# Delta rule in 64 by 64 blocks on quarter tiles, at 1.2 times the pace of the attention

## The chip, the cores and the metric

One core of one Trainium2 chip. The time is that of the device for one execution of the program, in microseconds; each value shown is one run.

## What is computed

Two layers of a decoder trunk over 256 tokens of width 1024, all in fp32. Each layer mixes tokens with three parallel branches, gates each branch, projects, and then runs a mixture of experts. The change touches one branch, the gated delta rule in chunks of 64 tokens (4 heads, 128 wide, 4 chunks):

```python
kk = jnp.einsum('bhnid,bhnjd->bhnij', k, k)
lower = jnp.where(strict, bt * kk * decay, 0.0)
sol = lax.linalg.triangular_solve(lower, rhs, left_side=True, lower=True, unit_diagonal=True)
u, w = sol[..., :DV], sol[..., DV:]
...
v_new = u_i - jnp.einsum('bhck,bhkv->bhcv', w_i, state)
o_i = jnp.einsum('bhck,bhkv->bhcv', qd_i, state) + jnp.einsum('bhcs,bhsv->bhcv', a_i, v_new)
state = state * gl_i[..., None, None] + jnp.einsum('bhck,bhcv->bhkv', kd_i, v_new)
```

The result is normalised per head (RMS) and multiplied by a gate. The other two branches are softmax attentions with 8 heads each.

## The kernel before, in words

Every engine has its own instruction stream, written out by hand. For the token mixing all of them walk through one list of steps, MIX, which `interleaved` (L164) weaves from three sequences: the delta rule (29 groups of steps), the attention (S: scores, PT: transposes of the probabilities, OP: product with the values; 16 heads in all) and the 24 products `gate0` to `gate23`, each 256 tokens by 128 columns in three passes (L641, L652, L656) over weights that ACT (L1140) and DVE (L1488) split into a high and a low part. A step owns one of eight PSUM banks, taken round robin; `arrived` waits until PE has filled it, `landed` until it has been read. From each sequence an even share goes into each of 29 turns, so that a gate (about 2.9 us of PE) or an attention step stands between a step of the delta rule and the next that needs it.

A pair of chunks (128 tokens) is one 128 by 128 block per head, in which the two 64 by 64 blocks off the diagonal are zero; t = 0, 1 counts the pairs. The steps of the delta rule:

- gn (norms of q and k, L804), gcc (cumulated decays, L810), gcb and gbt (decay and beta along rows, L817), kk and kq (products of k with k and q, L824). DVE makes the decay matrix DEC (L1634, L1638), ACT its exponential (L1293), POOL sets its upper triangle (L1944); DVE multiplies (L1646, L1652), and L1658 and L1659 make the first block inverse Y.
- tk, tv: k and v turned to tokens (transposes, L591); tx: Y turned into X.
- For levels 2 to 32 the inverse is doubled in place: t1 = CT X (L842; CT is LT under the level's mask, made by POOL at L1961, one level at a time), copied by ACT (L1298), then xd = Y T1 and yd = T1 Y (L852), which DVE subtracts from X and Y (L1683).
- wt (L860), then the scan over four chunks: vn (L874 and L876), ot (the output, L889 and L890) and su (the state, L896). DVE scales and adds the state (L1693, L1699).
- gr0, gr1: sums of squares of the output over a head by a matrix of ones (L901), after which ACT takes logarithm and exponential (L1313, L1316) and DVE scales (L1711, L1713).

In each of gcb, gbt, kk, kq, tx, t1, xd, yd and wt a group is 4 matmuls of 128 by 128 by 128, one a head:

```python
for h in range(GH):
    p = 4 * t + h
    a, b = (Y, T1) if name[0] == "x" else (T1, Y)
    mm = pe.matmul(o[:, h * P:(h + 1) * P], a[:, p, :], b[:, p, :], start=True, stop=True)
```

An fp32 matmul is two instructions in the trace. Other lines that the text names: L780 and L781 are the scores S, L797 and L799 OP, L1586 the probabilities, L1245 the high part of a branch's input, L970 in the experts a product of 64 output columns with 2 moving ones.

The order of MIX around the change (one turn between bars):

```
gn0-3 | gcc S0 gate0 | gcb0-1 S1 gate1 | gbt0-1 gate2 | kk0-1 S2 gate3 | kq0-1 S3 PT0 | tk0-1 gate4 | tv0-1 S4 PT1 gate5 | tx0-1 S5 OP0 PT2 gate6 | t1_2 gate7 | xd_2 yd_2 S6 PT3 gate8 | t1_4 S7 OP1 PT4 | xd_4 yd_4 gate9 | ... | ot3 PT15 gate22 | gate23 gr0 gr1 OP7
```

After MIX the branches' projections follow (br0 to br2), then the output projection and the experts.

## Time and profile before

| what | value |
|---|---|
| runs | 1246.57, 1239.50, 1241.94 us; median 1241.94 |
| profiled execution | 1243.9 us, its span 1242.0 us |
| mean granted TensorE clock | 0.958 of 2.4 GHz |
| PE busy | 1152.0 us (93%) |
| DVE, ACT, POOL busy | 534.3, 407.7, 65.8 us |
| DMA | 291.63 MB, mean 235 GB/s |
| steps of MIX, layer 0 | 143.28 to 309.29 us |
| steps of MIX, layer 1 | 757.37 to about 921 us |

The profile is of one execution. PE is TensorE's matmul, PEld its weight loads, which overlap matmuls; a matmul's end is modelled, so that the cost of one in a stream is read from start to start. In square brackets stands the idle time of the engine before an instruction and what ended it.

### The profile page before, as it was taken

The page shows a single profiled execution, that of the slowest core. Times are in us where ns is not written, and L with a number is a line of the kernel's source. Part 1 is how long each engine was busy: PE and PEld are TensorE (multiplying, and loading weights), DVE is VectorE, ACT ScalarE, POOL GpSimd, SP SyncE. Part 2 cuts the span into 40 slices and gives each one's busy share as a digit, 9 for nine tenths or more (in the row PEclk, how much of TensorE's full clock was granted, in tenths as well). Part 3 has the DMA queues.
Part 4 walks back from the last instruction along what each step waited for, and adds up shares of the span by engine and source line. Part 5 has one row for each costly group of instructions (what it writes and reads, how often), then busy time and mean ns, then how long its engine had stood idle before and what let it go on. Part 6 is the DMA issues. An engine that isn't in the chain of part 4 may idle for free.

```text
span 1242.0 us, 17237 instructions
## 1 busy us (share of the span) xinstructions
PE 1152.0 (93%) x7154; PEld 819.8 (66%) x7154; DVE 534.3 (43%) x1039; ACT 407.7 (33%) x748; POOL 65.8 (5%) x32
## 2 busy tenths in 40 slices
PE   5999989999896999999879999899998969999995
PEld 5998689988854444444379976899888444444442
DVE  3572685533935111111256627855448441111114
ACT  3445544433712111111234446444354121111111
POOL 0000052000100000000000001420001000000000
PEclk9999999988996999999979998999999969999998
DMA  7541511211677799999924423211144959999993
GB/s 264 203 139 43 203 69 69 69 69 69 218 312 316 291 426 427 429 425 426 415 79 160 154 85 136 69 69 69 69 170 140 402 205 415 428 427 427 430 428 150
DMA packets 62355, 291.63 MB, mean 235 GB/s; under 512 B 3741, under 2 KB 6085, under 8 KB 41285
## 3 DMA queue, kind: packets, MB, share of 16 engines
q1 hardware_dynamic: 61701, 286.32, 57.9%
q10 hardware_dynamic: 576, 4.19, 0.8%
q8 instruction: 59, 0.97, 0.3%
q14 instruction: 19, 0.16, 0.0%
HBM read 289.45 MB, written 1.05 MB: 234 GB/s over the span
## 4 chain that ended last, share of the span: by engine, by line
PE 84%; DVE 6%; ACT 3%; DMA 3%; issue 2%; POOL 1%; SPq 0%; POOLq 0%; DVEq 0%; ACTq 0%
PE bank L1006 17%; PE bank L641 9%; PE bank L652 9%; PE bank L656 9%; PE bank L1043 8%; PE bank L585 6%; PE bank L591 4%; DMA W<-in_w_in 3%; PE bank L852 3%; PE bank L954 2%; PE bank L842 1%; PE bank L955 1%; PE bank L982 1%; PE bank L781 1%; ACT w_hi L1140 1%
## 5 line engine op out<-in xcount | busy, mean ns | idle before, releaser
L656 PE MATMUL bank<-xh,W_lo 128*128 128x256 f32 (+1 forms) x1056 | 152.2, 283 | 0.0
L656 PEld LDWEIGHTS bank<-xh,W_lo 128*128 128x128 f32 (+1 forms) x1056 | 136.7, 188 | 1.0
L1006 PE MATMUL bank<-gdn_body,mv 128*64 128x512 f32 x384 | 126.2, 593 | 1.7 <-DVE mv L1867 0.8
L1488 DVE TENSOR_TENSOR W_lo<-W,hi_front 128x1024 fp32r<-128x1024 f32 x62 | 74.2, 1223 | 81.4 <-ACT hi_front L1140 81.0
L1488 DVE TENSOR_TENSOR W_lo<-W,w_hi 128x1024 fp32r<-128x1024 f32 (+3 forms) x102 | 97.8, 975 | 18.9 <-ACT w_hi L1140 17.6
L641 PE MATMUL bank<-xh,w_hi 128*128 128x256 f32 (+2 forms) x624 | 98.5, 296 | 3.0 <-ACT w_hi L1140 3.0
L1006 PE MATMUL bank<-W,mv 128*64 128x512 f32 x288 | 97.8, 592 | 0.0
L652 PE MATMUL bank<-xl,w_hi 128*128 128x256 f32 (+2 forms) x624 | 93.1, 286 | 3.5 <-POOL xl L1975 3.5
L1859 DVE SCALAR_TENSOR_TENSOR zs<-bank,slot_w,zs 128x512 f32<-128x512 f32 x16 | 12.0, 751 | 180.3 <-PE bank L1006 180.3
L641 PEld LDWEIGHTS bank<-xh,w_hi 128*128 128x128 f32 (+2 forms) x624 | 83.0, 189 | 5.9 <-issue 4.2
L1140 ACT ACTIVATE w_hi<-W 128x1024 fp32r<-128x1024 f32 (+3 forms) x102 | 80.4, 804 | 18.1 <-PE bank L652 18.1
L652 PEld LDWEIGHTS bank<-xl,w_hi 128*128 128x128 f32 (+2 forms) x624 | 81.8, 187 | 5.3 <-POOL xl L1975 4.3
L1006 PEld LDWEIGHTS bank<-gdn_body,mv 128*64 128x64 f32 x384 | 40.5, 137 | 59.0 <-issue 56.9
L1006 PE MATMUL bank<-gate_lo,mv 128*64 128x512 f32 x160 | 70.4, 593 | 0.0
L641 PE MATMUL bank<-xh,hi_front 128*128 128x256 f32 x432 | 62.6, 289 | 5.6 <-ACT hi_front L1140 4.9
L1140 ACT ACTIVATE hi_front<-W 128x1024 fp32r<-128x1024 f32 x62 | 61.8, 1050 | 8.0 <-DMA W<-in_w_in 8.0
L1873 DVE TENSOR_TENSOR oe_lo<-bank,oe_hi 128x512 fp32r<-128x512 f32 x32 | 22.0, 691 | 96.3 <-ACT oe_hi L1402 96.3
L652 PE MATMUL bank<-xl,hi_front 128*128 128x256 f32 x432 | 61.8, 287 | 0.0
L641 PEld LDWEIGHTS bank<-xh,hi_front 128*128 128x128 f32 x432 | 57.1, 196 | 6.5 <-issue 6.3
L1006 PEld LDWEIGHTS bank<-W,mv 128*64 128x64 f32 x288 | 31.1, 137 | 45.7 <-issue 45.7
L585 PE MATMUL bank<-W,mqk 128*128 128x512 f32 x128 | 55.8, 594 | 3.2 <-DVE mqk L1735 3.2
L652 PEld LDWEIGHTS bank<-xl,hi_front 128*128 128x128 f32 x432 | 56.8, 194 | 0.0
(296 smaller groups left out, 1844.9 us busy)
## 6 DMA issues: line engine op xcount, KB each, us to landing
W<-in_w_in SPq DMA_DIRECT2D x22, 2048.0 KB, 7.8
gdn_body<-in_w_gate SPq DMA_DIRECT2D x12, 2048.0 KB, 15.2
gdn_body<-in_w_up SPq DMA_DIRECT2D x12, 2048.0 KB, 18.2
W<-in_w_down SPq DMA_DIRECT2D x12, 2048.0 KB, 21.8
gdn_body<-in_w_down SPq DMA_DIRECT2D x12, 2048.0 KB, 20.4
W<-in_w_gate SPq DMA_DIRECT2D x10, 2048.0 KB, 18.4
W<-in_w_up SPq DMA_DIRECT2D x8, 2048.0 KB, 18.3
W<-in_w_branch SPq DMA_DIRECT2D x6, 2048.0 KB, 8.4
```

The lines of the kernel that those rows point to most:

```text
L585: mm = pe.matmul(o, a, b, start=i == 0, stop=i == len(pairs) - 1)
L591: mm = pe.transpose(o, src, ident)
L641: mm = pe.matmul(o, hi[:, k, :], a_hi[:, k, :], start=k == 0, stop=False)
L652: mm = pe.matmul(o, hi[:, k, :], a_lo[:, k, :], start=False, stop=False)
L656: mm = pe.matmul(o, lo[:, k, :], a_hi[:, k, :], start=False, stop=k == w_rows(j) - 1)
L852: mm = pe.matmul(o[:, h * P:(h + 1) * P], a[:, p, :], b[:, p, :], start=True, stop=True)
L954: pe.matmul(o[:, :], G[:, t, :], xt_hi[:, t, c], start=t == 0, stop=False)
L1006: mm = pe.matmul(o[CAP * odd:CAP * odd + CAP, :], xgT[:, k, CAP * odd:CAP * odd + CAP], w[odd][:, k, :], start=k == 0, stop=k == DK - 1)
L1043: mm = pe.matmul(o[r:r + CAP, :], hT_pair[:, k * P + r:k * P + r + CAP], w[odd][:, k, 512 * half:512 * half + 512], start=k == 0, stop=k == 3)
L1140: act.activation(hi_half(i), piece_of_w(i), ACT.Copy).then_inc(ev["hi_made"], 1)
L1488: dve.tensor_tensor(lo_half(i), piece_of_w(i), hi_half(i).bitcast(F32), ALU.subtract).then_inc(ev["lo_made"], 1)
L1873: dve.tensor_tensor(oe_lo[:, part], o[:, :], oe_hi[:, part].bitcast(F32), ALU.subtract)\
```

## The change

Only the 64 by 64 blocks on the diagonal are kept: tile p = 4t + h holds both chunks of a head's pair, the first on partitions 0 to 63, the second on 64 to 127, with 64 columns. `blocks` computes all 16 of them into one bank, so a step of both pairs is one group (gcb, gbt, kk, kq, tx, t1, xd, yd). T1, X, Y, LT, DEC, AT and CT are half as wide; CT has a buffer for each level, so POOL makes all five behind kk. The mask of the decay is added by DVE before the exponential. The scan computes u for all chunks ahead (uu), has the output in token order (oq from the state, oa from v_new), and the norm's sums come from DVE; tg turns the output back. The gate's sequence goes by (j / n) to the power 1.25, that of the delta rule by 1.2 j / n. The new order:

```
gn0-3 | gcc S0 | gcb S1 gate0 | gbt gate1 | kk kq S2 | tk0-1 S3 PT0 gate2 | tv0-1 gate3 | tx S4 PT1 | t1_2 S5 OP0 PT2 gate4 | xd_2 yd_2 t1_4 gate5 | xd_4 yd_4 S6 PT3 gate6 | t1_8 S7 OP1 PT4 | xd_8 yd_8 gate7 | t1_16 S8 PT5 gate8 | xd_16 yd_16 t1_32 S9 OP2 PT6 gate9 | yd_32 S10 PT7 gate10 | wt gate11 | uu0-1 S11 OP3 PT8 gate12 | su0 S12 PT9 gate13 | vn1 su1 gate14 | oq0 oa0 S13 OP4 PT10 gate15 | vn2 S14 PT11 | su2 gate16 | vn3 S15 OP5 PT12 gate17 | oq1 oa1 tg0 PT13 gate18 | gate19 | OP6 PT14 gate20 | PT15 gate21 | OP7 gate22 gate23
```

Its core, with the code of the engines' steps:

```diff
     c[:, C_TRI:C_TRI + P] = i <= j
+    ri, rj = i % GC, np.arange(GC)[None, :]
     for n, s in enumerate(LEVELS):
-        c[:, C_LVL + P * n:C_LVL + P * n + P] = (i // (2 * s) == j // (2 * s)) & (i % (2 * s) < s) & (j % (2 * s) >= s)
+        c[:, C_LVL + GC * n:C_LVL + GC * n + GC] = (ri // (2 * s) == rj // (2 * s)) & (ri % (2 * s) < s) & (rj % (2 * s) >= s)
...
-    groups = [["gn0", "gn1", "gn2", "gn3"], ["gcc"], ["gcb0", "gcb1"], ["gbt0", "gbt1"], ["kk0", "kk1"],
-              ["kq0", "kq1"], ["tk0", "tk1"], ["tv0", "tv1"], ["tx0", "tx1"]]
+    groups = [["gn0", "gn1", "gn2", "gn3"], ["gcc"], ["gcb"], ["gbt"], ["kk"], ["kq"], ["tk0", "tk1"], ["tv0", "tv1"], ["tx"]]
     for s in LEVELS[1:]:
-        groups.append([f"t1_{s}_0", f"t1_{s}_1"])
-        groups.append(([f"xd_{s}_0", f"xd_{s}_1"] if s < LEVELS[-1] else []) + [f"yd_{s}_0", f"yd_{s}_1"])
-    groups.append(["wt0", "wt1"])
-    for n in range(4):
-        groups.append([f"vn{n}"])
-        groups.append([f"ot{n}"] + ([f"su{n}"] if n < 3 else []))
-    groups.append(["gr0", "gr1"])
+        groups.append([f"t1_{s}"])
+        groups.append(([f"xd_{s}"] if s < LEVELS[-1] else []) + [f"yd_{s}"])
+    groups += [["wt0", "wt1"], ["uu0", "uu1"], ["su0"], ["vn1"], ["su1"], ["oq0", "oa0"], ["vn2"], ["su2"], ["vn3"], ["oq1", "oa1"]]
     att = []
     for a in range(2 * H + PT_LAG + 1):
         step = []
...
     gates = [[f"gate{c}"] for c in range(24)]
     out = []
     n = max(len(groups), len(att), len(gates))
-    late = []
     for i in range(n):
         for seq in (groups, att, gates):
-            for step in seq[i * len(seq) // n:(i + 1) * len(seq) // n]:
-                if seq is gates and int(step[0][4:]) >= 16 and f"yd_{LEVELS[-1]}_1" not in out:
-                    late.append(step)
-                else:
-                    while late and seq is gates:
-                        out += late.pop(0)
-                    out += step
-    assert not late
-    out.remove("gate23")
-    out.insert(out.index("gr0"), "gate23")
+            lo, hi = [int(len(seq) * min((j / n) ** 1.25 if seq is gates else 1.2 * j / n if seq is groups else j / n, 1.0) + 1e-9)
+                      for j in (i, i + 1)]
+            for step in seq[lo:hi]:
+                out += step
+    out.insert(out.index("oa1") + 1, "tg0")
     return out
...
-BACK = [f"br{n}_{j}" for n in range(NB) for j in range(4)] + ["wo0_0", "wo1_0", "wo0_1", "xb0", "xb1", "wo1_1", "rt", "xb2", "xb3", "rp"]
+BACK = ["br0_0", "br0_1", "tg1", "br0_2", "br0_3"] + [f"br{n}_{j}" for n in range(1, NB) for j in range(4)] + ["wo0_0", "wo1_0", "wo0_1", "xb0", "xb1", "wo1_1", "rt", "xb2", "xb3", "rp"]
...
+    def blocks(o, operands):
+        for p in range(8):
+            for r in (0, GC):
+                a, b = operands(p, slice(r, r + GC))
+                mm = pe.matmul(o[r:r + GC, p * GC:(p + 1) * GC], a, b, start=True, stop=True)
+        return mm
...
+        if name == "wt1":
+            return
...
+            for p in range(8):
+                for r in (0, GC):
+                    tok = slice(p // 4 * P + r, p // 4 * P + r + GC)
+                    k = cv[:, 4 + p % 4, tok]
+                    mm = pe.matmul(o[r:r + GC, p * GC:(p + 1) * GC], k, k if name == "kk" else cv[:, p % 4, tok],
+                                   start=True, stop=True)
...
+        elif name == "tx":
+            pe.wait_ge(ev["y_first"], since("y_first") + 1)
+            mm = blocks(o, lambda p, c: (Y[c, p, :], ident[c, c]))
+        elif name.startswith("t1_"):
+            n = LEVELS.index(int(name[3:]))
+            pe.wait_ge(ev["ct_ready"], since("ct_ready") + n)
+            landed(pe, "tx" if n == 1 else f"xd_{LEVELS[n - 1]}")
+            mm = blocks(o, lambda p, c: (CT[n][c, p, :], X[c, p, :]))
+        elif name[:3] in ("xd_", "yd_"):
+            n = LEVELS.index(int(name[3:]))
+            landed(pe, f"t1_{name[3:]}")
+            if n > 1:
+                landed(pe, f"yd_{LEVELS[n - 1]}")
+            a, b = (Y, T1) if name[0] == "x" else (T1, Y)
+            mm = blocks(o, lambda p, c: (a[c, p, :], b[c, p, :]))
+        elif name == "wt0":
+            landed(pe, f"yd_{LEVELS[-1]}")
+            landed(pe, "tk1")
+            landed(pe, "tk0")
+            o2 = claim(pe, "wt1")
+            for p in range(8):
+                for b, r in ((o, 0), (o2, GC)):
+                    mm = pe.matmul(b[:, p * GC:(p + 1) * GC], RK[r:r + GC, p, :], Y[r:r + GC, p, :], start=True, stop=True)
+                    if p == 7:
+                        mm.then_inc(full("wt1" if r else "wt0"), 1)
+            return
+        elif name.startswith("uu"):
...
+            landed(pe, "tv0")
+            landed(pe, "tv1")
...
+                for r in (0, GC):
+                    mm = pe.matmul(o[r:r + GC, h * P:(h + 1) * P], Y[r:r + GC, 4 * t + h, :], RV[r:r + GC, 4 * t + h, :],
+                                   start=True, stop=True)
+        elif name.startswith("su"):
+            n = int(name[2:])
+            t, r = n // 2, GC * (n % 2)
+            landed(pe, f"vn{n}" if n else "uu0")
...
+                mm = pe.matmul(o[:, h * P:(h + 1) * P], KD[r:r + GC, 4 * t + h, :], U[r:r + GC, t, h * P:(h + 1) * P],
+                               start=True, stop=True)
+        elif name.startswith("vn"):
+            n = int(name[2:])
+            t, r = n // 2, GC * (n % 2)
+            landed(pe, f"wt{n % 2}")
+            landed(pe, f"su{n - 1}")
...
+                mm = pe.matmul(o[r:r + GC, h * P:(h + 1) * P], WT[:, n % 2, p * GC:(p + 1) * GC], state[n - 1][:, h, :],
+                               start=True, stop=True)
+        elif name.startswith("oq"):
...
+            landed(pe, f"su{2 * t}")
+            if t:
+                landed(pe, "su1")
...
+                for r in (0, GC):
+                    n = 2 * t + r // GC
+                    if n:
+                        mm = pe.matmul(o[r:r + GC, h * P:(h + 1) * P], cv[:, h, n * GC:(n + 1) * GC], state[n - 1][:, h, :],
+                                       start=True, stop=True)
+        elif name.startswith("oa"):
+            t = int(name[2:])
+            landed(pe, "kq")
+            landed(pe, f"uu{t}")
+            landed(pe, f"vn{2 * t + 1}")
+            if t:
+                landed(pe, "vn2")
...
+                for r in (0, GC):
+                    mm = pe.matmul(o[r:r + GC, h * P:(h + 1) * P], AT[r:r + GC, 4 * t + h, :],
+                                   U[r:r + GC, t, h * P:(h + 1) * P], start=True, stop=True)
+        elif name.startswith("tg"):
+            t = int(name[2:])
+            pe.wait_ge(ev["on_ready"], since("on_ready") + (t + 1))
...
+                mm = turn(o[:, h * P:(h + 1) * P], o_tok[:, t, h * P:(h + 1) * P])
...
+            act.activation(g_last, g_last, ACT.Exp)
...
+            act.wait_ge(ev["decay_diff"], since("decay_diff") + 1)
+            act.activation(DEC, DEC, ACT.Exp).then_inc(ev["decay_exp"], 1)
+        elif name == "tx" or name.startswith("t1_"):
...
+            o = arrived(act, name)
+            act.activation(U[:, int(name[2:]), :], o[:, :], ACT.Copy).then_inc(free(name), 1)
+        elif name.startswith("oq"):
...
+            r = 0 if t else GC
...
+            for h in range(GH):
+                ins = act.activation(o_dec[r:P, t, h * P:(h + 1) * P], o[r:P, h * P:(h + 1) * P], ACT.Copy,
+                                     scale=tex[r:P, 1, t, h:h + 1])
+            ins.then_inc(free(name), 1)
+        elif name == "vn3":
+            output_rstd(0)
+    def output_rstd(t):
+        act.wait_ge(ev["osq_ready"], since("osq_ready") + (t + 1))
+        part = ossq[:, 4 * t:4 * t + 4]
+        link(act.activation(part, part, ACT.Ln, scale=1.0 / P, bias=eps))
+        act.activation(part, part, ACT.Exp, scale=-0.5).then_inc(ev["orstd_ready"], 1)
...
+    output_rstd(1)
+    output_hi(0)
+    make_hi(*range(PIECE[J_BR, 0], PIECE[J_BR, 4 * P]))
...
+            dve.tensor_tensor(DEC.rearrange("p (t h) c -> p t h c", t=TT), o[:, :].rearrange("p (t h c) -> p t h c", t=TT, h=4),
+                              gcc[:, :, 0:4].unsqueeze(3).broadcast_to([P, TT, 4, GC]), ALU.subtract).then_inc(free(name), 1)
+            landed(dve, name)
+            dve.tensor_tensor(DEC, DEC, masks8(cst[:, C_NEG:C_NEG + GC]), ALU.add).then_inc(ev["decay_diff"], 1)
+            dve.wait_ge(ev["tok_exp"], since("tok_exp") + 1)
+            link(dve.tensor_tensor(tex[:, 3, :, :], tex[:, 1, :, :], small[:, 4, :, 4:8], ALU.mult))
+        elif name == "gbt":
+            dve.wait_ge(ev["decay_exp"], since("decay_exp") + 1)
...
+            dve.tensor_tensor(LT, halves(o[:, :], 8), DEC, ALU.mult).then_inc(free(name), 1)
+        elif name == "kk":
+            landed(dve, "gbt")
...
+            dve.tensor_tensor(LT, halves(o[:, :], 8), LT, ALU.mult).then_inc(free(name), 1)
+            landed(dve, "kk")
+            link(dve.tensor_tensor(T1, LT, masks8(level(0)), ALU.mult))
+            for r in (0, GC):
+                ins = dve.tensor_tensor(Y[r:r + GC], ident[r:r + GC, r:r + GC].unsqueeze(1).broadcast_to([GC, 8, GC]),
+                                        T1[r:r + GC], ALU.subtract)
+            ins.then_inc(ev["y_first"], 1)
+        elif name == "kq":
...
+            dve.tensor_tensor(AT, halves(o[:, :], 8), DEC, ALU.mult).then_inc(free(name), 1)
...
+            if name == "xd_2":
+                landed(dve, "tx")
+            dve.tensor_tensor(dst, dst, halves(o[:, :], 8), ALU.subtract).then_inc(free(name), 1)
+        elif name.startswith("su"):
...
+            if n == 0:
+                dve.tensor_copy(state[0], halves(o[:, :], 4)).then_inc(free(name), 1)
+            else:
+                dve.tensor_tensor(state[n], state[n], halves(o[:, :], 4), ALU.add).then_inc(free(name), 1)
+        elif name.startswith("vn"):
+            n = int(name[2:])
+            t, r = n // 2, GC * (n % 2)
+            if n < 3:
+                landed(dve, f"su{n - 1}")
+                link(dve.tensor_tensor(state[n], state[n - 1], rows4(g_last[:, 4 * (n - 1):4 * n]), ALU.mult))
+            landed(dve, f"uu{t}")
...
+            dve.tensor_tensor(U[r:r + GC, t, :], U[r:r + GC, t, :], o[r:r + GC, :], ALU.subtract).then_inc(free(name), 1)
+            if n == 3:
+                output_scale(0)
+        elif name.startswith("oa"):
+            t = int(name[2:])
+            r = 0 if t else GC
+            landed(dve, f"oq{t}")
+            o = arrived(dve, name)
+            if t == 0:
+                dve.tensor_copy(o_tok[0:GC, 0, :], o[0:GC, :])
+            dve.tensor_tensor(o_tok[r:P, t, :], o[r:P, :], o_dec[r:P, t, :], ALU.add).then_inc(free(name), 1)
+            landed(dve, name)
+            link(dve.tensor_tensor(o_sq, o_tok[:, t, :], o_tok[:, t, :], ALU.mult))
+            dve.tensor_reduce(ossq[:, 4 * t:4 * t + 4], o_sq.rearrange("p (h c) -> p h c", c=P), AX.X, ALU.add)\
+               .then_inc(ev["osq_ready"], 1)
+        elif name.startswith("tg"):
+            output_gate(int(name[2:]))
+    def output_scale(t):
+        dve.wait_ge(ev["orstd_ready"], since("orstd_ready") + (t + 1))
+        part = halves(o_tok[:, t, :], 4)
+        dve.tensor_tensor(part, part, rows4(ossq[:, 4 * t:4 * t + 4]), ALU.mult).then_inc(ev["on_ready"], 1)
+    def output_gate(t):
+        tok = slice(t * P, (t + 1) * P)
+        o = arrived(dve, f"tg{t}")
+        dve.scalar_tensor_tensor(oT[1][:, :, tok], halves(o[:, :], 4), pc[:, R_ON:R_ON + 1], zs[:, :, tok],
+                                 ALU.mult, ALU.mult).then_inc(free(f"tg{t}"), 1)
...
+    output_scale(1)
+    dve.wait_ge(ev["oh_made"], since("oh_made") + 1)
+    dve.tensor_tensor(branch_halves(0)[1], oT[0][:, :, :], branch_halves(0)[0].bitcast(F32), ALU.subtract)\
+       .then_inc(ev["o_mla_lo"], 1)
+    make_lo(*range(PIECE[J_BR, 0], PIECE[J_BR, 4 * P]))
...
+            if n == 0 and i == 2:
+                output_gate(1)
...
-    pool.tensor_tensor(DEC[:, :, :], DEC[:, :, :], tri_bd.unsqueeze(1).broadcast_to([P, 8, P]), ALU.mult)\
-        .then_inc(ev["decay_ready"], 1)
-    pool.wait_ge(ev["decay_ready"], since("decay_ready") + 1)
     landed(pool, "fF")
     pool.tensor_copy(fq[64:80, :, :], fe[64:80, 0, :].unsqueeze(1).broadcast_to([16, H, T])).then_inc(ev["fext_ready"], 1)
...
-    landed(pool, "kk0")
-    landed(pool, "kk1")
+    landed(pool, "kk")
     for n in range(1, len(LEVELS)):
-        if n > 1:
-            arrived(pool, f"t1_{LEVELS[n - 1]}_1")
-        pool.tensor_tensor(CT[:, :, :], LT, level(n).unsqueeze(1).broadcast_to([P, 8, P]), ALU.mult)\
-            .then_inc(ev["ct_ready"], 1)
-        if n == 1:
-            arrived(pool, "kq1")
-            landed(pool, "gcb0")
-            landed(pool, "gcb1")
-            for t in range(TT):
-                q = cv[:, 0:4, t * P:(t + 1) * P]
-                ins = pool.tensor_tensor(q, q, EGC[:, 4 * t:4 * t + 4, :], ALU.mult)
-            ins.then_inc(ev["qd_ready"], 1)
+        pool.tensor_tensor(CT[n], LT, level(n).unsqueeze(1).broadcast_to([P, 8, GC]), ALU.mult).then_inc(ev["ct_ready"], 1)
     for n in (1, 2):
         pool.wait_ge(ev["oh_made"], since("oh_made") + (n + 1))
```

## Rows read from the trace of the kernel before

**Rows 1.** The page, part 4, the chain that ended last: shares of the span by engine.

```profile
PE 84%; DVE 6%; ACT 3%; DMA 3%; issue 2%; POOL 1%; SPq 0%; POOLq 0%; DVEq 0%; ACTq 0%
```

**Rows 2.** Windows view: stretch, us, busy PE PEld DVE ACT POOL, PEclk, DMA share, GB/s.

```profile
143.28:309.29 166.01, 162.24 (x1237) 149.45 (x1237) 92.19 (x196) 72.22 (x163) 26.59 (x11) 0.95 0.21 73
...
757.37:921.00 163.63, 160.40 (x1237) 146.75 (x1237) 91.76 (x196) 72.50 (x163) 26.58 (x11) 0.96 0.21 75
```

**Rows 3.** Timeline of PE, layer 0 (start us, us, instructions): full-width blocks.

```profile
193.52 3.73 PE L852 MATMUL bank<-gdn_mem 128*128 128x128 f32 x32
197.09 0.39 PE L780 MATMUL bank<-mqk 96*128 96x128 f32 x2
```

**Rows 4.** Groups by form, PE, 141 to 349 us: busy, mean ns.

```profile
L852 PE MATMUL bank<-gdn_mem 128*128 128x128 f32 x144 | 16.9, 275 | 0.0
L842 PE MATMUL bank<-gdn_mem 128*128 128x128 f32 x80 | 9.7, 275 | 0.0
```

**Rows 5.** Timeline of PE, layer 0: scores (L781) and 64-column products (L797, L799).

```profile
179.57 0.60 PE L781 MATMUL bank<-mqk 96*128 96x256 f32 x2
180.01 0.49 PE L591 MATMUL bank<-cst,sm 128*128 128x128 f32 x3
...
184.29 0.60 PE L781 MATMUL bank<-mqk 96*128 96x256 f32 x2
184.82 0.65 PE L797 MATMUL bank<-pt,mv 128*64 128x256 f32 x4
185.30 0.39 PE L799 MATMUL bank<-pt,mv 128*64 128x128 f32 x4
```

**Rows 6.** Timeline, and group by form, of the narrow products of the experts (L970).

```profile
444.90 0.41 PE L970 MATMUL bank<-comb_pair,onehot 128*64 128x2 f32 x8
...
L970 PE MATMUL bank<-comb_pair,onehot 128*64 128x2 f32 x128 | 6.5, 203 | 0.0
```

**Rows 7.** Timeline of PE, layer 0: steps of the scan over chunks.

```profile
257.13 1.10 PE L890 MATMUL bank<-gdn_mem,mqk 64*128 64x64 f32 x8
258.07 1.11 PE L896 MATMUL bank<-mqk,gdn_mem 64*128 64x128 f32 x8
259.11 0.49 PE L780 MATMUL bank<-fqk 80*128 80x128 f32 x2
...
263.13 0.43 PE L874 MATMUL bank<-gdn_mem 128*64 128x128 f32 x2
...
265.02 1.22 PE L641 MATMUL bank<-xh,w_hi 128*128 128x256 f32 x8
...
267.99 0.33 PE L889 MATMUL bank<-gdn_mem,mqk 128*128 128x64 f32 x2
268.25 0.43 PE L890 MATMUL bank<-gdn_mem,mqk 64*128 64x64 f32 x2
268.61 0.43 PE L889 MATMUL bank<-gdn_mem,mqk 128*128 128x64 f32 x2
...
270.70 1.11 PE L896 MATMUL bank<-mqk,gdn_mem 64*128 64x128 f32 x8
...
306.67 1.88 PE L901 MATMUL bank<-gdn_mem,cst 128*128 128x512 f32 x4
```

**Rows 8.** Timelines of DVE, POOL and PE, layer 0, ahead of the first wait of PE.

```profile
163.99 2.87 DVE L1658 TENSOR_TENSOR gdn_mem<-gdn_mem,cst 128x1024 f32<-128x1024 f32 x1
166.89 3.26 DVE L1659 TENSOR_TENSOR gdn_mem<-cst,gdn_mem 128x1024 f32<-128x1024 f32 x1
...
165.85 3.22 POOL L1961 TENSOR_TENSOR gdn_mem<-gdn_mem,cst 128x1024 f32<-128x1024 f32 x1
...
172.79 0.87 PE L591 MATMUL bank<-cst,sm 128*128 128x128 f32 x3 [3.77 <-DVE sm L1586]
```

**Rows 9.** Timelines of ACT and PE, layer 0, at the end of the stage.

```profile
307.15 1.05 ACT L1245 ACTIVATE xh<-o_mla 128x1024 fp32r<-128x1024 f32 x1
...
316.74 0.72 PE L641 MATMUL bank<-xh,w_hi 128*128 128x256 f32 x4 [1.49 <-ACT w_hi L1140]
```

More of the change, by code:

```diff
@@ L1240, in output_hi @@
                     if n == 1:
-                        act.wait_ge(ev["og_ready"], since("og_ready") + 2)
+                        for t in range(TT):
+                            landed(act, f"tg{t}")
                     else:
@@ L1257, in step_act @@
                             make_hi(PIECE[J_GATE, 0] + c + 2)
-                        elif c == 22:
-                            landed(act, "ot3")
-                            landed(act, "su2")
-                            act.activation(EGC[:, :, :].rearrange("p (a b) c -> p a (b c)", b=2), oT[1],
-                                           ACT.Square).then_inc(ev["osq_ready"], 1)
                     elif name[0] == "S" and name[1:].isdigit():
```

235 lines of the change are left out of this document (45 added, 190 removed).

## The prediction, made before the changed kernel was run

> **What bounds the kernel now.** I read the chain that ended last first: PE carries 84% of it [rows 1], so the question is what the change does to PE's instruction stream. Next the windows of the stage that the diff touches: in layer 0 it lasts 166.01 us with PE busy for 162.24, in layer 1 163.63 us with 160.40 [rows 2]. DVE (92 us) and ACT (72 us) are half idle there. The stage is PE work end to end, and time taken from PE's stream comes off the end unless a wait takes its place. The stage runs at a mean granted clock of 0.95 and 0.96 [rows 2]; as the clock is either 1.2 or 2.4 GHz, that means 16.6 and 13.1 us at the lower one, or 8.3 and 6.5 us of delay.
>
> **Pitch of the full-width steps.** The timeline gives cost by starts, since a matmul's own duration overlaps the next. A pair of full-width groups (8 matmuls, 16 instructions, as fp32 takes two each) is half of the x32 entry: 197.09 - 193.52 = 3.57 us for 32, so 0.112 us each and 1.79 us a pair [rows 3]. L852 has 144 such instructions and L842 80 [rows 4]; L817 (gcb, gbt) and L824 (kk, kq) have 32 each and L860 (wt) 16 of the same shape, so 304 instructions, 19 pairs of groups, 34 us of PE a layer.
>
> **Steps in blocks.** 18 of these 19 pairs (gcb, gbt, kk, kq, five t1, four xd, five yd) become one group each of 16 matmuls of 64 output rows and 64 columns: 32 instructions. Their price hangs on two things.
> (a) Whether two quarter tiles run at once. Two 64-column tiles with all 128 rows do: two L797 matmuls (4 instructions, 256 columns) take 185.30 - 184.82 = 0.48 us, while L781 at the same length needs 180.01 - 179.57 = 0.44 us for 2 [rows 5].
> (b) Whether short instructions can be issued that fast. The eight L970 (64 output columns, 2 moving) start within 0.41 us less the duration of the last, 0.20: 0.21/7 = 0.030 us each [rows 6].
> Low end: 32 x 0.029 = 0.93 us. High end, if the two quarters take turns: a 64-column load every 0.058 us, 32 x 0.058 = 1.86 us. L890 (64 rows, 64 moving columns) gives 0.94/8 = 0.118 us [rows 7], 3.8 us a group, but it loads 128 columns as the full-width ones do, so I keep it out. I take 0.93, because the nearest rows in shape of load are (a) and (b). Saving: 18 x (1.79 - 0.93) = 15.5 us a layer. tx (8 transposes, now 32 short instructions) and wt (32 instructions at 0.112 if alone, 1.79 us if its two row halves overlap) come out even.
> The diagonal pair differs from (a) in one respect: the two tiles lie in different rows as well, and write the two partition halves of one bank. The Trainium skill, TensorEngine Tiling, Restrictions and Gotchas, says that "Different row tiles cannot access same PSUM bank simultaneously"; by that rule each block group would take the high end. No row here has two row tiles at once, and the same page's key properties call quarter tiles independent. I take that as the first rival.
>
> **The scan.** Before, from starts [rows 7]: vn0 about 1.0 and vn1 to vn3 265.02 - 263.13 = 1.89 each (6.7 together); ot0 0.94 and ot1 to ot3 270.70 - 267.99 = 2.71 each (9.1); three su of 1.04 (3.1); gr0 and gr1 1.9. Sum 20.8 us. After: uu0 and uu1 32 instructions, oa0 and oa1 32, of 128 columns on two tiles, 0.112/2 each, 1.8 + 1.8; oq0 8 instructions one after another and oq1 16 on two column tiles, 0.9 each; three vn of 8, 2.7; three su, 3.1; eight transposes 0.9; gcc two matmuls more, four instructions at 0.112, 0.4. Sum 12.5. Saving 8.3 us a layer. DVE and ACT lose work too (512 elements a partition for 1024), which is worth nothing by itself.
>
> **Change of tile shape.** L781's stream ends at 184.29 + 0.44 and L797 starts 0.09 later [rows 5]; L890 and L889 in turns take 0.36 us for two [rows 7], 0.13 over the pitch of L890 alone. Some 28 new borders (fourteen places where blocks stand between full-width work) at 0.1: +2.8 us.
>
> **Waits that come forward.** PE waits 3.77 us for PT0's probabilities, behind DVE's L1658 and L1659, at 2.87 and 3.26 us while POOL's L1961 runs [rows 8]. After, T1 halves (1.45), but Y is two instructions of 64 partitions and still 512 elements a partition each (3.26), and POOL now issues its five masks right there. DVE behind kk: 0.7 + 1.45 + 3.26 + kq 0.7 + S2 0.7 + probabilities 1.8 = 8.6 us; PE has kq, S2, tk0, tk1 and S3 in that time, about 3, since only gates 0 and 1 have gone ahead where four gates did. Wait 5.9 for 3.8: +2.1. Queued behind it on PE are gate2 and tv; nobody else waits.
> Further on three borders have no gate between producer and user: xd_2 to t1_4 and xd_16 to t1_32 (0.7 us of DVE against yd's 0.93 of PE: about 0.3 each), and vn1 to su1 (0.25 + 0.6 + 0.1 = 0.95); vn2 to su2 has only S14 and PT11 (0.4). Sum +2.0. Masks (CT) cost nothing: POOL makes all five at once.
> At the end gr0, gr1 and OP7 stood between gate23 and the branches and covered ACT's copy of the attention output (1.05 us from 307.15) and the first weight pieces; now gate23 is last, so about 2.5 us of PE wait appear. Against it stands the 1.49 us wait at 316.74, which came from ACT being late with gr's logarithms and exponentials, now gone [rows 9]. Net +1.0.
>
> **Sum.** 15.5 + 8.3 - 2.8 - 2.1 - 2.0 - 1.0 = 15.9 us a layer, 31.8 in both. Of the delay by the lower clock in layer 0 [rows 2] part followed ot1 and ot2, which leave the array waiting at each change of shape; I give back 2 us of it. 1243.9 us is the profiled run's own time (span 1242.0), 2 over the median of 1241.94: 1243.9 - 33.8 = 1210.1, or 1208 on the median's scale. After the stage everything hangs on PE and on loads that start when it ends, so both layers move as a whole.
>
> **Rivals.**
> *Quarters take turns* (slower side). Price: 17 groups with both rows and columns split x 0.93 = 15.8, uu and oa 1.8 each, wt 1.8: 21.2 us a layer, 42 in all: 1208 + 42 = 1250. It decides against the change from 15.9 us a layer on, so at about three quarters of that price. For it: no row shows two row tiles at once. Against: 64-column tiles overlap fully. 10%. The rule on banks of the Trainium skill (TensorEngine Tiling, Restrictions and Gotchas) would lead here.
> *Waits take the place.* The chain of t1, copy, xd, subtraction runs at 1.2 times the pace with fewer gates ahead of it. If each of the ten chain steps shows 0.7 us more, 7 us a layer: 1222. For it: DVE and ACT work in order, and POOL beside DVE made L1658 cost 2.87. Against: before, no wait shows after PT0. 13%.
> *The clock.* If the block groups leave PE at half clock for 13 us more a layer, 6.5 us each: 1221. For it: the lower clock came right after ot1. Against: blocks have no change of shape inside. 10%.
> *More comes back.* If the delay by the lower clock and half of the waits go, 6 us a layer: 1196. 7%.
> The forecast has the remaining 60%, with its own range 1200 to 1218.
>
> **Numbers.** About 0.5% (6 us) is what a measurement of this kernel can tell from no change. Faster by more than that: the forecast, both middle rivals and the gain, and a little of the turns, 0.88. Same: 0.06, the middle of partial overlap (1236 to 1248). Slower: 0.06. The range 1192 to 1238 leaves out most of the first rival and the tails.
>
> **What would show it.** The block groups' starts: 32 instructions in about 0.95 us, in pairs a few ns apart, is right; 1.8 is the first rival. The stage 143 to 309 should shrink to about 150 us, PT0's wait grow to about 6 us, waits of under 1 us stand before t1_4, su1 and su2, and one of 2 to 3 us before br0. Wrong would be: waits of PE over 10 us a layer, a granted clock below 0.93 in the stage, or block groups over 1.3 us.

## The result, and the profile after

Before, median 1241.9 us (1239.5 to 1246.57); after, **1210.95 us** (1210.37 to 1214.03). The ratio is 0.975, with an interval of 0.972 to 0.978. The forecast was 1208, inside 1192 to 1238. The profiled execution of after took 1210.9 us, its span is 1209.2.

The page of the changed kernel: the chain that ended last by engine, and busy time, share and instructions by engine. PE still carries 84% [rows 1], now with 7826 instructions.

```profile
PE 84%; DVE 6%; DMA 3%; issue 3%; ACT 3%; POOL 1%; SPq 0%; POOLq 0%; DVEq 0%; ACTq 0%
...
PE 1113.0 (92%) x7826; PEld 777.4 (64%) x7826; DVE 525.8 (43%) x1027; ACT 396.8 (33%) x744; POOL 42.2 (3%) x26
```

The windows view of the two mixing stages of after, from the end of the wait before `gn` to the end of gate23 (columns as in [rows 2]):

```profile
142.61:289.10 146.49, 139.63 (x1568) 125.50 (x1568) 88.18 (x192) 66.03 (x158) 14.52 (x8) 0.98 0.23 83
739.72:886.26 146.54, 139.70 (x1568) 125.58 (x1568) 88.29 (x192) 66.02 (x158) 14.49 (x8) 0.98 0.23 83
```

The stage went from 166.01 to 146.49 us in layer 0 and from 163.63 to 146.54 in layer 1. The prediction said about 150. Three things changed at once: PE is busy for 21 to 23 us less, it is idle for 6.8 us where it was 3.8 and 3.2, and the granted clock rose from 0.95 and 0.96 to 0.98.

The timeline of PE in after, layer 0, with steps in blocks. From row to row it gives the cost, as in [rows 3]:

```profile
176.37 1.15 PE L757 MATMUL bank<-cst,gdn_mem 64*64 64x64 f32 x32
177.44 0.49 PE L784 MATMUL bank<-mqk 96*128 96x128 f32 x2
...
184.68 3.18 PE L757 MATMUL bank<-gdn_mem 64*64 64x64 f32 x96
187.79 1.22 PE L635 MATMUL bank<-xh,w_hi 128*128 128x256 f32 x8
```

A block group of 32 instructions takes 1.07 us to the start of the next step, and three in a row 3.11, 1.04 each, where a full-width pair took 1.79. The x96 row is xd_2, yd_2 and t1_4 with no idle time between them: the wait forecast before t1_4 isn't there. Inside the first group the starts of the matmuls come in pairs, one for each quarter: 7 ns between the two, 58 ns from pair to pair, and the weight loads start in the same pairs. That is 0.029 us an instruction; the rest of the 1.07 us stands behind the first pair (107 ns to the second) and behind the last instruction (148 ns to the next step).

PE's timeline in after, layer 0: the waits, one in the scan and one at the end of the stage, and the steps `oq0` and `oa0`.

```profile
167.28 0.87 PE L585 MATMUL bank<-cst,sm 128*128 128x128 f32 x3 [5.43 <-DVE sm L1590]
167.80 2.05 PE L635 MATMUL bank<-xh,w_hi 128*128 128x256 f32 x8
...
242.45 1.13 PE L877 MATMUL bank<-gdn_mem 64*128 64x128 f32 x8 [0.97 <-DVE gdn_mem L1694]
...
246.56 1.09 PE L898 MATMUL bank<-mqk,gdn_mem 128*64 128x128 f32 x8
247.58 1.09 PE L909 MATMUL bank<-gdn_mem 64*64 64x128 f32 x16
...
291.62 1.19 PE L635 MATMUL bank<-xh,w_hi 128*128 128x256 f32 x4 [2.52 <-ACT w_hi L1155]
```

PT0's wait is 5.43 us for 3.77 [rows 8]. The eight products behind it take 1.86 us where they take 1.04 elsewhere: they run at 1.2 GHz. `su1` waits 0.97, `su2` 0.44, and `br0` 2.52. The wait of 1.49 at 316.74 [rows 9] is gone. The windows view of after shows the clock of the first stretch and of one behind it:

```profile
165.00:170.00 5.00, 2.72 (x13) 2.75 (x14) 5.00 (x11) 1.20 (x5) 1.98 (x2) 0.50 0.02 5
172.70:176.20 3.50, 3.50 (x33) 3.50 (x30) 2.42 (x3) 1.33 (x2) 0.00 (x0) 1.00 0.00 0
```

**Where the time went.** For each PE instruction of a stage I took the time from its start to the next start, less the idle time, and multiplied it by the granted clock of that moment: its cost at 2.4 GHz. The sums, in us:

```
                                 layer 0              layer 1        forecast
PE work at 2.4 GHz            153.7 -> 137.4       154.0 -> 137.3
  gained                         +16.4                +16.7            +21.0
  blocks (18 pairs)         31.8 -> 18.8: +13.0        same            +15.5
  scan, tg0 and gcc         20.4 -> 13.2: +7.2         same             +8.3
  tx and wt                       -0.4                 same                0
  gates' products           70.7 -> 72.4: -1.7        -1.6         }    -2.8
  scores                    11.0 -> 12.7: -1.6         same        }
idle time of PE             3.8 -> 6.8: -3.1      3.2 -> 6.8: -3.6      -4.1
delay by the lower clock    8.5 -> 2.3: +6.2      6.4 -> 2.4: +4.0      +1.0
end of stage to out product 40.1 -> 41.6: -1.5   40.0 -> 41.7: -1.7     -1.0
sum                              +18.0                +15.4            +16.9
```

(One matmul record is missing from layer 1 of after, and 0.5 us is added for it. Outside these stretches 0.6 us was lost.) The sum of the prediction holds to 0.2 us a layer in the mean, and two of its terms don't: PE's own work fell by 4.5 us less than said, and in the stage the clock gave back 4 us more. Each covered the other, so that the time came within 3 us of 1208 is in good part luck.

### The profile page after: what moved, and what is told of

Its sections match the earlier page's. It is cut to its first block, busy times and chain, and to the rows that moved or that the text cites. A ratio compares the mean times of both kernels' runs of the same rounds, so it can differ in the third digit from the quotient of the medians.

```text
span 1209.2 us, 18519 instructions
## 1 busy us (share of the span) xinstructions
PE 1113.0 (92%) x7826; PEld 777.4 (64%) x7826; DVE 525.8 (43%) x1027; ACT 396.8 (33%) x744; POOL 42.2 (3%) x26
## 4 chain that ended last, share of the span: by engine, by line
PE 84%; DVE 6%; DMA 3%; issue 3%; ACT 3%; POOL 1%; SPq 0%; POOLq 0%; DVEq 0%; ACTq 0%
PE bank L1021 17%; PE bank L635 10%; PE bank L646 10%; PE bank L650 10%; PE bank L1058 9%; PE bank L579 6%; PE bank L585 4%; PE bank L757 3%; DMA W<-in_w_in 3%; PE bank L969 2%; PE bank L970 1%; PE bank L997 1%; PE bank L998 1%; PE bank L785 1%; PE bank L784 1%
## 5 line engine op out<-in xcount | busy, mean ns | idle before, releaser
L1492 DVE TENSOR_TENSOR W_lo<-W,hi_front 128x1024 fp32r<-128x1024 f32 x62 | 74.2, 1223 | 81.0 <-ACT hi_front L1155 80.6
L1492 DVE TENSOR_TENSOR W_lo<-W,w_hi 128x1024 fp32r<-128x1024 f32 (+3 forms) x102 | 97.0, 965 | 19.2 <-ACT w_hi L1155 17.8
```

The source lines that it names most:

```text
L1492: dve.tensor_tensor(lo_half(i), piece_of_w(i), hi_half(i).bitcast(F32), ALU.subtract).then_inc(ev["lo_made"], 1)
```

## The experiments

All are edits of the changed kernel, but for the last, which edits the kernel before. Medians are of 4 or more runs in turns with the kernel before, whose median beside them was 1242 to 1246.

**1 and 2. Do the quarters overlap?** The loops inside a group are turned round, so that all matmuls of one row half come first. Instructions, operands and results stay the same.

```diff
-                    for p in range(8):
-                        for r in (0, GC):
+                    for r in (0, GC):
+                        for p in range(8):
                             a, b = operands(p, slice(r, r + GC))
```

> The 17 groups that go through blocks issue their 16 matmuls by halves: first the eight of partitions 0 to 63, then the eight of 64 to 127, so that neighbours in the stream share a quarter tile. Same instructions, same count. Theory (the saving is that two quarter tiles run at once): each group goes from the 0.98 us between first and last start seen in the changed kernel to about 1.86 us, 0.9 us more, 15 us a layer, 30 in all: about 1241 us, so nearly the whole gain is gone. Rival (the saving is fewer columns, order does not matter): 1211 us and groups of 0.98 us.

Measured: 1234.6 us, ratio 0.992 (0.990 to 0.995). The timeline of PE in this kernel, the group that stands at 176.37 in after:

```profile
181.35 1.90 PE L757 MATMUL bank<-cst,gdn_mem 64*64 64x64 f32 x32
183.17 0.49 PE L784 MATMUL bank<-mqk 96*128 96x128 f32 x2
```

1.82 us against 1.07: the high end of the forecast (1.86) and nearly its low end, made by nothing but the order of the same 32 instructions. Each further group in a row adds 1.50. Over 17 groups, PE's work at 2.4 GHz is 11.1 us a layer longer, and 2.9 us more go to the lower clock; the stage takes 160.48 us for 146.49. Sorted, the starts of the instructions stand 58 ns apart one by one where by turns a pair has 58 ns. So the two quarters do run at once, and the order by turns is what lets them. The rival by which order doesn't matter falls. The time is 6 us under the 1241 that the theory gave, since groups in a row cost 1.50 and not 1.86; the traced run was the slowest of the four (1239.8 us).

The same for `wt`, `uu` and `oa`:

```diff
-                        for h in range(GH):
-                            for r in (0, GC):
+                        for r in (0, GC):
+                            for h in range(GH):
```

> wt, uu and oa alone issue by halves, the blocks stay as they are. Theory: wt goes from 1.9 to about 3.6 us (128-column loads at 0.112 us each), the two uu from 1.9 together to 3.6, each oa from 1.0 to 1.8, so about 5 us a layer, 10 in all: about 1221 us. If two row halves that load 128 columns did not overlap in the changed kernel, wt stays at 1.9 and the sum is 7 us. Rival (order does not matter): 1211 us.

Measured: 1219.6 us, ratio 0.983 (0.980 to 0.986). The timeline of PE around `wt` and `uu`:

```profile
223.88 3.46 PE L860 MATMUL bank<-gdn_mem 64*128 64x64 f32 x32
227.27 2.07 PE L635 MATMUL bank<-xh,w_hi 128*128 128x256 f32 x8
...
231.73 2.56 PE L870 MATMUL bank<-gdn_mem 64*64 64x128 f32 x32
234.23 0.49 PE L784 MATMUL bank<-fqk 80*128 80x128 f32 x2
```

`wt` takes 3.39 us for 1.94, `uu` 2.50 for 1.89, `oa` 1.5 for 1.02 each: 3.0 us a layer. Some 1.8 us a layer more go to the lower clock, and `su2` no longer waits. The theory had 5 us of PE's work; 3.0 came, and the clock brought the time near the forecast of 1221. The windows view gives a clock of 0.53 for the 3.43 us behind `wt`:

```profile
223.88:227.27 3.39, 3.39 (x34) 3.27 (x33) 1.22 (x1) 1.93 (x3) 0.00 (x0) 0.97 0.00 0
227.27:230.70 3.43, 3.43 (x18) 3.43 (x17) 0.00 (x0) 0.60 (x1) 0.00 (x0) 0.53 0.00 0
```

PE was busy without a break before that. What had changed was that the array's halves worked one after the other.

**3, 4 and 8. What does the order of the steps cost?** Three edits of the planner: all sequences at an even pace; gate2 alone put ahead of PT0; and only the gates' exponent taken away, with the pace of 1.2 kept.

```diff
-  ... min((j / n) ** 1.25 if seq is gates else 1.2 * j / n if seq is groups else j / n, 1.0) ...
+  ... min(j / n, 1.0) ...                                     (even pace)
+  ... min(1.2 * j / n if seq is groups else j / n, 1.0) ...   (gates even)
...
+    out.remove("gate2")                                       (gate2)
+    out.insert(out.index("PT0"), "gate2")
```

> All three sequences are woven evenly, as before the change: pace 1.2 and exponent 1.25 are gone, everything else stays. Theory (the pace itself costs the wait at PT0, about 2 us a layer, and gives nothing, since PE has no wait in the chain): four gates stand ahead of PT0 again, its wait of 5.4 us falls to about 2.5; about 1206 us. Rival (the pace is needed, as the scan's end would otherwise hang over the last gate): the waits at the end of the stage grow by 2 to 4 us a layer and the time is 1211 to 1216 us.

> One step moves: gate2 stands ahead of PT0 instead of behind it. Theory (PE waits for DVE there, DVE's work does not depend on gate2): the wait of 5.4 us falls to about 2.6, 2.8 us a layer, and more where the lower clock follows the wait: about 1205 us. Rival (DVE is the bound of this stretch and its delay goes on to tv, gate3 and tx): the wait at PT0 shrinks, but others of the same sum stand behind it; 1210 us.

> The gates go evenly again (exponent 1 for 1.25), the delta rule keeps its pace of 1.2. This parts the two halves of the run with the even pace (1200.0 us). Theory (what costs is that gates are missing ahead of PT0): most of its 11 us come back here, about 1202 us. Rival (it is the pace of the delta rule): 1208 to 1211 us.

Measured: even pace 1200.0 us (ratio 0.966, 0.964 to 0.968), gate2 1203.9 (0.968, 0.966 to 0.970), gates even **1198.3** (0.964, 0.961 to 0.966). PT0's waits in the three, from their timelines, in this order:

```profile
168.75 0.52 PE L585 MATMUL bank<-cst,sm 128*128 128x128 f32 x3 [1.93 <-DVE sm L1590]
```
```profile
167.68 0.52 PE L587 MATMUL bank<-cst,sm 128*128 128x128 f32 x3 [2.63 <-DVE sm L1592]
```
```profile
172.12 0.52 PE L585 MATMUL bank<-cst,sm 128*128 128x128 f32 x3 [2.63 <-DVE sm L1590]
```

One product of 2.8 us moved ahead of the wait shortens it by 2.8 us, so it was bare idle time; two layers give 5.6, and 7.0 were gained. The exponent alone is worth 12.7 us (up to 2 of it can be the clock around the experts, see experiment 9), and taking away the pace as well adds nothing. The price was in the gates kept back, not in the pace of the delta rule. With gates even there is no stretch at the lower clock behind PT0; with gate2 moved there is one of 3.4 us in place of 6.8, and with the even pace one of 3.4 us in layer 1 alone.

**5 and 7. Why is PT0 late?** In one edit POOL waits for PT0 before it makes its five masks; in the other Y is made from 128 partitions at once, with an identity of 64 columns added to the constants.

```diff
+                arrived(pool, "PT0")
                 for n in range(1, len(LEVELS)):
                     pool.tensor_tensor(CT[n], ...
```
```diff
-                        for r in (0, GC):
-                            ins = dve.tensor_tensor(Y[r:r + GC], ident[r:r + GC, r:r + GC]..., T1[r:r + GC], ALU.subtract)
+                        ins = dve.tensor_tensor(Y, masks8(cst[:, C_EYE:C_EYE + GC]), T1, ALU.subtract)
```

> Against the changed kernel only this: POOL makes its five masks CT behind PT0 instead of at once behind kk. Theory (DVE is slowed by POOL beside it): Y falls from 3.31 us for its two instructions to about 1.4 and the two multiplications L1590 from 2.34 to 0.55 us, so PE's wait at PT0 falls from 5.4 to about 1.7 us in each layer, 3.7 each and something more by the clock: about 1202 us. Rival (DVE's long ones are long by themselves): the durations stay and the time is 1211 us or, as t1_2 then waits for its mask, more.

> Y, the identity less T1, is one DVE instruction on 128 partitions, from a constant that holds the 64 by 64 identity twice, instead of two on 64 partitions. Theory (a DVE instruction costs by elements a partition, so two halves cost double): 3.31 us become about 1.65, the wait at PT0 falls from 5.4 to about 3.8 us, 3 us in both layers: about 1207 us. Rival (PE's wait is set elsewhere): 1211 us.

Measured: 1200.0 us (ratio 0.966, 0.963 to 0.968) and 1207.8 (0.972, 0.969 to 0.975). DVE and POOL in after, layer 0, while PE waits; then DVE with the masks moved:

```profile
160.10 3.31 DVE L1654 TENSOR_TENSOR gdn_mem<-cst,gdn_mem 64x512 f32<-64x512 f32 x2
163.44 0.69 DVE L1659 TENSOR_TENSOR gdn_mem<-bank,gdn_mem 128x512 f32<-128x512 f32 x1
...
164.80 2.34 DVE L1590 TENSOR_SCALAR sm<-sm,att 128x128 f32<-128x128 f32 x2
...
159.48 7.50 POOL L1970 TENSOR_TENSOR gdn_mem<-gdn_mem,cst 128x512 f32<-128x512 f32 x5 [9.71 <-DVE gdn_mem L1650]
```
```profile
161.15 1.39 DVE L1654 TENSOR_TENSOR gdn_mem<-cst,gdn_mem 64x512 f32<-64x512 f32 x2
...
163.92 0.55 DVE L1590 TENSOR_SCALAR sm<-sm,att 128x128 f32<-128x128 f32 x2
```

The same two instructions of Y take 3.31 us beside POOL and 1.39 alone, the two of the probabilities 2.34 and 0.55. L1659, whose one input is a bank, takes 0.69 in both. 3.7 us of PT0's 5.43 are this; the wait falls to 1.72, and a new one of 0.76 appears in the next product, before its third pass (on DVE's L1492, now beside POOL). The other edit halves Y (1.65 us for 3.31), and the wait falls to 3.76. The Trainium skill (SBUF — State Buffer, Who interferes with whom) has DVE and GpSimd share one pair of ports that goes to one of them for a whole instruction, with operations of two SBUF inputs among those that need it and those with at most one, outside certain modes, not; `tensor_scalar`, as in L1590, is among those that can enter such a mode. The rows agree as to which instructions are slowed; that L1590 runs in such a mode is not shown here.

**6 and 9. The end of the stage.** First, oq1, oa1, tg0 and OP7 are put behind gate23. Then, in place of that, ScalarE's and VectorE's own order is changed:

```diff
+    for name in ("oq1", "oa1", "tg0", "OP7"):                 (6)
+        out.remove(name)
+        out.append(name)
...
+                        if c == 23:                           (9, ACT; L1265)
+                            make_hi(*range(PIECE[J_BR, 0], PIECE[J_BR, 2 * P]))
                         o = arrived(act, name)
...
-                output_rstd(1)
                 output_hi(0)
-                make_hi(*range(PIECE[J_BR, 0], PIECE[J_BR, 4 * P]))
+                make_hi(*range(PIECE[J_BR, 2 * P], PIECE[J_BR, 4 * P]))
+                output_rstd(1)
...
-                output_scale(1)                               (9, DVE: behind make_lo)
```

> The last steps oq1, oa1, tg0 and OP7 stand behind gate23 instead of ahead of gate18 and gate22. Theory (PE's 2.5 us wait ahead of br0 is ACT's copy and first weight pieces behind gate23, with no PE work to cover them): the four steps (3.2 us of PE) cover it, the wait goes and with it the lower clock behind it, 3 to 4 us a layer: about 1204 us. Rival (ACT and DVE are only given the end of the scan to do first, so that the copy is as late as before): the wait stays at about 2.5 us behind the moved steps, or grows, 1211 to 1216 us.

> The changed kernel, with ScalarE's and VectorE's work around the end of the mixing stage put in another order: ScalarE makes the high halves of the first two branch pieces before it waits for the last gate product, copies the attention output right behind that product's copy, and takes output_rstd(1) only then; VectorE takes output_scale(1) behind the low halves. Theory (the 2.52 us before the first branch product are a row of four short ScalarE operations behind the last gate product, 0.38 copy, 0.5 reciprocal root, 1.06 copy of the attention output, 0.55 high half, and two of them needn't stand there): the wait falls to about 1.5, 1 us a layer is gained, 1209 us against 1211, a little less if the half-clock stretch behind it goes too. Rival (VectorE's low half of the attention output, which waits for the same copy, or the transposes of the head outputs behind output_scale(1) are late next): the wait only moves into the first branch products, 1211 or more.

Measured: 1213.3 us (ratio 0.977, 0.974 to 0.979) and **1206.3** (0.972, 0.969 to 0.976). In the first, the wait before `br0` grew to 3.20 us: `output_rstd(1)` waits for the reduction of what oa1 made, and the copy of the attention output stands behind it on ScalarE. That rival held. In the second, the timeline of PE, layer 0:

```profile
290.43 0.74 PE L635 MATMUL bank<-xh,w_hi 128*128 128x256 f32 x4 [1.42 <-ACT xh L1261]
...
291.68 0.74 PE L646 MATMUL bank<-xl,w_hi 128*128 128x256 f32 x4 [0.52 <-DVE xl L1731]
```

1.94 us of waits for 2.52: 1.2 us in two layers. In layer 0 the 3.4 us at 1.2 GHz behind this wait are gone as well; in layer 1 they stay. From the end of gate23 to the out product the two layers together are 1.9 us shorter. 4.6 us were gained, 4.9 between the two profiled executions, and most of the rest lies behind that, where the edit changes nothing. The windows view (columns as in [rows 2]) from the out product of layer 0 to the end of the wait before `gn` in layer 1, after and experiment 9:

```profile
330.71:739.72 409.01, 380.40 (x2053) 227.72 (x2053) 138.32 (x270) 105.27 (x175) 1.70 (x2) 0.95 0.75 305
```
```profile
329.07:736.08 407.01, 378.98 (x2053) 225.95 (x2053) 138.16 (x270) 105.23 (x175) 1.70 (x2) 0.95 0.75 306
```

The two long stretches at the lower clock in here, at either end of the experts, last 20.5 us each in after and 17.1 in experiment 9. In the traces of after and of experiments 1 to 11 this part takes 408.8 to 409.1 us with 20.5 us each and 406.9 to 407.1 with 17.1 each (experiments 6 to 9). What decides between them no run shows, so 2 us of a difference between two of these kernels can belong to no edit.

**10 and 11. Together.** Gates even, Y at once and the masks behind PT0; then with the order of experiment 9 as well.

> The changed kernel with three of the single edits together: gates spread evenly (exponent 1), Y in one instruction on 128 partitions, and GpSimd's masks behind PT0. Theory (all three feed the same wait before PT0, 5.4 us in the changed kernel, and the half-clock stretch behind it): the wait goes to nothing or nearly, so together they give what the best one gives and what was left of the wait, 1.5 to 2.5 us a layer more: 1195 us, from 1192 to 1198. Rival (the gain of each of them, 13, 3 and 11 us, was mostly that the clock didn't fall, which can be had only once): 1197 to 1199, as with the gates alone.

> The three edits together and the new order of the end. Theory: the two wait at different places, so their gains add: 1193 us, 2 below the three alone. Rival: no further gain, because what follows the last gate product is bounded by the copy of the attention output whatever stands around it.

Measured: 1193.0 us (ratio 0.960, 0.957 to 0.963) and **1192.3** (0.960, 0.957 to 0.962). In both PE waits nowhere for PT0. The three give 18 us over the changed kernel, against 13 for the best of them: theory held, at its better end. The order of the end adds 0.7 us here, less than the intervals can tell, where it gave 4.6 alone. In the traces the wait before `br0` falls from 2.52 to 1.94 us in both layers, as in experiment 9, so the rival's reason doesn't hold; but layer 0 of experiment 10 had no lower clock behind that wait to win back, and the 2 us around the experts are not in this pair. The last version beats both kernels.

**12. Where did the clock of before go?** The kernel before, with ot1 to ot3 in two rows of one shape in place of two shapes in turns (the one `start` is then the first matmul's, the one `stop` the last's):

```diff
+                        for h in range(GH if n else 0):
+                            dst = o[:, h * 64:(h + 1) * 64]
+                            pe.matmul(dst, state[:, h, :], cv[...], start=h == 0, stop=False)
                         for h in range(GH):
...
-                            if n:
-                                pe.matmul(dst, state[:, h, :], cv[...], start=True, stop=False)
```

> The kernel before, with ot1, ot2 and ot3 issued in another order: first the four products of the state (128 rows), then the four of the values (64 rows), instead of the two shapes in turns. The question is where the 6.2 and 4.0 us come from that the changed kernel got back from the clock in its two mixing stages (delay by the lower clock 8.5 and 6.4 us before, 2.3 and 2.4 after), where 2 us in all were forecast. Theory (the shapes in turns leave the array half used, and the stretches at 1.2 GHz at 271.8, 285.4 and 299.1 follow each of the three): an ot costs about 2.1 us for 2.71 at full clock, 1.8 us a layer, and the three stretches go, 6.8 us of delay in layer 0 and 4 to 5 in layer 1: 1242 - 3.6 - 11 = 1227, a granted clock of 0.98 in the stage. Rival (the stretches have another cause, such as 64-row products in general, or the four-head scan work around them): only the 3.6 us, 1238, with the clock still at 0.95 and 0.96.

Measured: 1227.9 us against 1245.8, ratio 0.986 (0.984 to 0.988). The timeline of PE in it, ot1 and what follows:

```profile
270.55 1.00 PE L887 MATMUL bank<-gdn_mem,mqk 128*128 128x64 f32 x8
271.48 1.10 PE L891 MATMUL bank<-gdn_mem,mqk 64*128 64x64 f32 x8
272.42 1.11 PE L897 MATMUL bank<-mqk,gdn_mem 64*128 64x128 f32 x8
```

An ot takes 1.87 us up to the start of su where it took 2.71 [rows 7], so 2.5 us a layer are the matmuls' own. The clock in the scan, from the windows views of the kernel before and of this one:

```profile
266.00:303.00 37.00, 37.00 (x236) 32.90 (x235) 11.84 (x26) 10.17 (x22) 0.00 (x0) 0.82 0.16 58
```
```profile
268.00:303.00 35.00, 35.00 (x283) 31.64 (x281) 13.07 (x28) 14.12 (x30) 0.00 (x0) 1.00 0.16 61
```

0.82 of 37 us is 6.7 us of delay, and it is gone; theory held on this point. The profiled execution was this kernel's slowest run (1233.7) and gained 10 us in its span. Its stage lost 4.7 and 4.2 us to the lower clock, for 8.5 and 6.4, part of that in a stretch of 6.8 us at the start of each stage, which the kernel before had in layer 1 only. So the scan's clock of before was spent by the two shapes in turns. They don't cost it every time: in layer 1 of before only ot2 was followed by a stretch, of 3.4 us. Whether the faster runs lack the stretch at the start can't be seen.

## Why the prediction was right, and where it was not

**PE's stream bounds the stage.** Right: the idle time of PE in the stage stays under 7 us a layer and what left PE's stream left the time.

**The blocks: quarters overlap.** Right in mechanism. The price of 0.029 an instruction is what the pairs show inside a group. But a group costs 1.04 to 1.07 us for 0.93, because its first pair and its last instruction take longer, and the 18 groups (L757 without tx, and L830) come to 18.8 us a layer where 16.7 were forecast: the saving is 13.0 and not 15.5. In the order by halves an instruction costs 0.057, the forecast's high end. The Trainium skill's rule that different row tiles cannot access the same PSUM bank at once (TensorEngine Tiling, Restrictions and Gotchas) would have given about 1.82 us in either order. The two quarters write the two partition halves of one bank, and took 1.07: the measurement decides, and for this pair the rule doesn't hold.

**The scan.** 7.2 us for 8.3, and the forecast had four transposes more (tg1, 0.35 us, which stands behind the stage). The borders are in here too: `vn` 1.04 for 0.9, `oq` and `oa` 1.02 for 0.9 each.

**Changes of shape.** Forecast 2.8 us; the gates' products and the scores alone, whose instructions are the same in both kernels, cost 3.3 us more. The last instruction of a gate's third pass takes 0.21 us ahead of a step in blocks, where before it took 0.12 ahead of a full-width one: the 0.1 a border is right. What the borders took inside the groups comes on top, and the forecast had no term for it. The three terms of PE's work together were 4.5 us a layer too good, 2.5 of it in the blocks: **one of the two mis-sized terms**, the other being the clock.

**PT0's wait.** 5.43 for 5.9, right in its place, its size and its cause: DVE's chain ran 8.5 us from kk's product to the probabilities, the prediction had 8.6. Two of its pieces missed and cancelled: T1 took 0.73 us for 1.45, as it began just ahead of POOL (at 159.37 and 159.48), and the probabilities 2.34 for 1.8. (8.6 less about 3 is 5.6, too, and not 5.9.) What the prediction left out is the clock: 4.5 us of products ran behind it at half speed, 2.3 us a layer. The waits before t1_4 and t1_32 (0.6 together) did not come; `su1` 0.97 for 0.95 and `su2` 0.44 for 0.4 came. In all 3.1 and 3.6 us for 4.1.

**The end.** The wait before `br0` is 2.52 us for about 2.5, and the 1.49 is gone. But the 1.0 us more of waiting didn't come, as a wait inside the branches' products, in PE's timeline of before and of after, shrank by as much:

```profile
324.55 0.74 PE L652 MATMUL bank<-xl,w_hi 128*128 128x256 f32 x4 [1.39 <-POOL xl L1975]
```
```profile
305.91 0.74 PE L646 MATMUL bank<-xl,w_hi 128*128 128x256 f32 x4 [0.34 <-POOL xl L1974]
```

PE's waits from the end of the stage to the out product are 4.8 us in both kernels. The 1.5 and 1.7 us that this part grew by are the lower clock behind the wait before `br0`, which took 1.6 us a layer. That they came near the 1.0 is luck.

**The clock, the other mis-sized term.** Forecast 1 us a layer, found 6.2 and 4.0 in the stage; 1.6 a layer were lost again right behind it. The prediction read that stretches followed ot1 and ot2, but gave back 2 us of the 15 at stake. Experiment 12 shows that the scan's stretches hung on the two shapes in turns, which the change takes out whole: 6.8 us of delay in layer 0 and 1.7 in layer 1. Another 3.0 of layer 1 stood at the start of its stage, ahead of all that the change touches in the scan. Such a stretch of 6.8 us is there in both layers of experiments 1 and 12, in layer 1 alone in before and experiment 3, and in neither in after; no run shows what decides it, so these 3.0 can't be put down to the change.

**The rivals.** Quarters in turns (10%) fell with the first row of the trace. Waits in place of the work (13%) showed at none of the ten steps that it named: from tx to yd_32 PE never stands idle. The clock went the other way: the rival of more coming back (7%) was right as to the clock and wrong as to the waits, which grew from 3.8 and 3.2 to 6.8 us in the stage; it did not reach 1196 because PE's work gave less, too.

What stays open: the same wait of 2.52 us before `br0` was followed by 3.4 us at 1.2 GHz in both layers of after, by none in both layers of the even pace, and by one in layer 1 alone in experiment 10. What decides it was not settled by any run here.

## What to carry to other kernels

Put matmuls on quarter tiles by turns between the quarters; the same instructions sorted by quarter cost 1.6 times as much. Price a stretch at the lower clock as a term of its own wherever PE idles for some us or where shapes alternate: the change in it was 4 to 6 us a layer here, more than that in all the waits together. When independent work is moved away from the place where a chain starts, look at what fills the first wait: one gate product ahead of it was worth 7 us, and the exponent on the gates' pace cost 13 of the 50 us between the kernel before and the best version.

## What the runs showed of the hardware that was not expected

- Two 64 by 64 quarter tiles on a diagonal, in one bank, run at once: 32 instructions in 1.04 us by turns, 1.5 to 1.8 sorted.
- `wt` (64 rows, 128 columns, the two row halves in two banks) overlaps as well: 1.94 us by turns, 3.39 sorted.
- The granted clock fell behind stretches in which PE had no idle time at all: behind ot1 to ot3 in layer 0 of before (in layer 1 behind ot2 alone) and, in both layers, behind `wt` sorted by halves (0.53 for 3.43 us in layer 0).
- The long stretches at the lower clock at either end of the experts take 20.5 us each in some traces and 17.1 in others, 2 us of the time between two layers, whatever the edit.
- DVE beside POOL: Y 3.31 us for 1.39, the probabilities 2.34 for 0.55; with an input from a bank, 0.69 for 0.69.
